# A re-planned order of work for a whole decoder layer on eight cores, with its values projected in one run

## The diff under test

The plan is made anew. It keeps a running time, estimates when each PSUM bank comes free, gives a job the bank that opens first, and takes a unit or side work by which of the two can start and which stream is behind. Each engine but TensorE gets its own order of the list, by a lag per kind of step. The order of a macro step's projections changes: the first head pair's keys, then r, then all eight value tiles in one run (TMW holds one weight for it), then the second to fourth pairs' keys. Converted tokens of the later steps are made ahead, beside earlier work, stored in DRAM (h_s) and loaded back in three transfers per step. The halo's attention is spread over the side work of the last stage. The feed-forward of one step is interleaved with the output projection of the next, with six instead of four row tiles (TK); t = 2's output projection and feed-forward up to half of the down projection stand beside attention and no longer in the tail. In the last step w_down is read once into the keys' and values' space, and its rows are finished one after another. In gated linear attention the four KE products are dropped, and the factor is applied to the state update.

```diff
+JOB_US = 2.972
+UNIT_US = 1.5
+UNIT_MIN_US = 3.662
+AHEAD = 0.03
...
+PAUSE_US = {'dX': 13.0, 'hT': 12.0, 'hX': 10.0, 'fD': 1.0}
...
-FM_NAMES = ["LR", "GK0", "GK1", "GQ0", "GQ1", "Q0", "Q1", "Q2", "Q3", "K0", "K1", "K2", "K3"]
+FM_NAMES = ["LR", "GK0", "GK1", "GQ0", "GQ1", "Q0", "K0", "K1", "Q1", "K2", "K3", "Q2", "Q3"]
...
+    def ready(self, step):
+
+        n_jobs = len(all_jobs(step))
+        t = sorted(self.open_at[b] for b in self.allowed)[n_jobs - 1] if n_jobs else 0.0
+        if step in PAUSE:
+            before, us = PAUSE[step]
+            t = max(t, self.at[self.pos[before]] + us)
+        return t
+
+    def add(self, step, weight=0.0, jobs=()):
+        self.now = max(self.now, self.ready(step))
+        end = self.now + weight * JOB_US
         for key in jobs:
-            if banks is None:
-                b = self.allowed[self.rot % len(self.allowed)]
-                self.rot += 1
-            else:
-                b = banks[jobs.index(key)]
+            b = min(self.allowed, key=lambda x: (self.open_at[x], self.used[x]))
             self.bank[key] = b
             self.cnt[key] = self.used[b]
             self.used[b] += 1
-        self.cum += weight
+            self.open_at[b] = 1e9 if key[0] == "fd" else end + hold(key)
+        self.now = end
         self.pos[step] = len(self.items)
         self.items.append(("S", step))
+        self.at.append(self.now)
+        if step[0] == "fU":
+            for x in range(len(FGROUPS[step[1]][step[2]])):
+                self.open_at[self.bank[("fd", step[1], step[2], x)]] = end + 1.0 + 0.8 * (x + 1)
 
     def it(self, n):
+        self.now = max(self.now, self.last_it + UNIT_MIN_US)
+        self.last_it = self.now
         self.items.append(("I", n))
+        self.at.append(self.now)
+        self.now += UNIT_US
+
+    def order(self, lag):
+
+        late = [t + (lag.get(x[1][0], 0.0) if x[0] == "S" else 0.0) for x, t in zip(self.items, self.at)]
+        return [self.items[i] for i in sorted(range(len(late)), key=lambda i: (late[i], i))]
...
+def macro(t):
+
+    out = []
     if t == 0:
+        out += [[("cv", 0)], [("cv", 1)], [("cvh",)], [("cv", 2)]]
+    for hf in range(2):
+        out += [[("fm", t, n, hf)] for n in ("LR", "GK0", "GK1")]
+    out += [[("tm", t, "GV", j)] for j in range(8)]
+    for n in ("GQ0", "GQ1", "Q0"):
+        out.append([("fm", t, n, 0)])
         if t == 0:
+            out.append([("hfm", n)])
+    out += [[("fm", t, "K0", 0)], [("fm", t, "K0", 1)]]
+    for j in range(4):
+        out.append([("tm", t, "R", j), ("sr", 4 * t + j), ("srm", 4 * t + j)])
+    if t == 0:
+        out.append([("hr",), ("hsr",), ("hsrm",)])
+    for hf in range(2):
+        out += [[("tm", t, "V", 4 * hf + j)] for j in range(4)]
+    out += [[("fm", t, "K1", 0)], [("fm", t, "K1", 1)], [("fm", t, "Q1", 0)]]
+    if t == 0:
+        out.append([("hfm", "Q1")])
+    out += [[("fm", t, "K2", 0)], [("fm", t, "K2", 1)]]
+    for hf in range(2):
+        out += [[("fm", t, "K3", hf)]]
+        if t < 3:
+            out.append([("hl", t + 1, hf)])
+    for n in ("Q2", "Q3"):
+        out.append([("fm", t, n, 0)])
         if t == 0:
+            out.append([("hfm", n)])
+    if t < 3:
+        out.append([("hl", t + 1, 2)])
     return out
 
 
...
+def f_rows(t, gi):
+
+    out = []
+    for g in (gi, gi + 1):
+        for c in range(11):
+            out.append(("fD", t, g, c))
+            if g == 0 and t < 3 and c % 3 == 1:
+                out.append(("dW", t + 1, c // 3))
+        out.append(("fU", t, g))
+        for j in sorted({j for j, _ in FGROUPS[t][g]}):
+            if all(any((j, hf) in x for x in FGROUPS[t][:g + 1]) for hf in range(2)):
+                out += [("fS", t, j), ("fR", t, j), ("fN", t, j), ("fW", t, j)]
     return out
 
...
+    def with_ahead(t, groups, seen=0):
+
+        if t == 3:
+            return groups
+        out, k = [], 0
+        for i, g in enumerate(groups):
+            want = (i + 1) * 24 // len(groups)
+            if g[0][0] == "hl":
+                want = max(want, 8 * (g[0][2] + 1))
+            while k < want:
+                out.append([("hc", 24 * (t + 1) + k)])
+                k += 1
+            out.append(g)
+        return out
+
+    c0 = cut(0, ("tm", 0, "V", 1))
+    pre, rest = macros[0][:c0], macros[0][c0:]
+    macros[0] = with_ahead(0, rest)
+    for t in (1, 2):
+        macros[t] = with_ahead(t, macros[t])
+    cuts = [0] + [cut(t, ("fm", t, "K3", 1)) for t in (1, 2, 3)]
+    stages = [macros[t][cuts[t]:] + macros[t + 1][:cuts[t + 1]] for t in range(3)]
+    last = list(macros[3][cuts[3]:])
+
+    sizes = [len(g) for g in stages] + [len(last)]
+    total = sum(sizes)
+    k, seen, mixed = 0, 0, []
+    for g in stages + [last]:
+        n = len(g)
+        want = NPREP if g is last else (seen + n) * NPREP // total
+        mixed.append(spread(g, prep[k:want]))
+        k, seen = want, seen + n
+    stages, last = mixed[:3], mixed[3]
+
     hs = h_steps()
...
+    last = spread(last, [[x] for x in hs[:hs.index(("hF",))]])
+    last.append([("sw",)])
+    last += [[x] for x in [("dL", 0)] + [("dW", 0, q) for q in range(4)] + hs[hs.index(("hF",)):] + [("dK", 0, j) for j in range(4)] + d_rows(0, 0) + d_rows(0, 2)]
+    tail = []
+    for t in range(4):
+        part = [("dX", t, kc) for kc in range(8)] + e_steps(t)
+        if t == 3:
+            es = part[8:]
+            part = part[:8]
+            for i, x in enumerate(es):
+                part.append(x)
+                if i % 9 == 5 and i // 9 < 6:
+                    part.append(("wk", i // 9))
+            part += f_rows(3, 0) + f_rows(3, 2)
+            tail += part
+            break
+        part += ([("dL", t + 1)] if t < 2 else []) + [("dK", t + 1, 0), ("dK", t + 1, 1)]
+        part += f_rows(t, 0)
+        if t == 2:
+            last += [[x] for x in part]
+            tail += [("dL", 3)] + d_rows(3, 0) + [("dK", 3, 2), ("dK", 3, 3)] + d_rows(3, 2) + f_rows(2, 2)
+        else:
+            part += d_rows(t + 1, 0) + [("dK", t + 1, 2), ("dK", t + 1, 3)]
+            part += f_rows(t, 2)[:12] + d_rows(t + 1, 2) + f_rows(t, 2)[12:]
+            last += [[x] for x in part]
+    stages.append(last)
+    tail = [[x] for x in tail]
...
+    for g in pre:
+        put(g)
+    pl.allowed = [6, 7]
+    pl.it(-1)
+    pl.it(0)
+    n = 0
+    for t, groups in enumerate(stages):
+        units = [i for i, u in enumerate(UNITS) if u.t == t]
+        weights = [max(sum(step_weight(s) for s in g), 0.02) for g in groups]
+        total, used, k, x = sum(weights), 0.0, 0, (1 if t == 0 else 0)
+        while k < len(groups) or x < len(units):
+            n = units[0] + x
+            if x < len(units) and n + 3 < NU and any(s not in pl.pos for s in needs(UNITS[n + 3])):
+                side = True
+            elif k >= len(groups):
+                side = False
+            else:
+                held = any(s[0] == "dL" and n - 1 < LAST_OF[4 * s[1] + 3] + 4 for s in groups[k])
+                at_side = max([pl.now] + [pl.ready(s) for s in groups[k]])
+                at_unit = max(pl.now, pl.last_it + UNIT_MIN_US)
+                share_u, share_s = x / len(units), used / total
+                if held:
+                    side = False
+                elif x >= len(units):
+                    side = True
+                elif share_s <= share_u:
+                    side = not (at_side > pl.now + SIDE and at_unit < at_side and share_u < share_s + AHEAD)
+                else:
+                    side = at_unit > pl.now + SIDE and at_side < at_unit and share_s < share_u + AHEAD
+            if side:
+                put(groups[k])
+                used += weights[k]
+                k += 1
+            else:
+                pl.it(n)
+                x += 1
+    for n in range(NU, NU + 4):
+        pl.it(n)
+    pl.allowed = list(range(8))
+    pl.tail_at = len(pl.items)
+    for g in tail:
+        put(g)
     return pl
...
+ACT_ITEMS, DVE_ITEMS, POOL_ITEMS, SP_ITEMS = [PL.order(x) for x in (ACT_LAG, DVE_LAG, POOL_LAG, SP_LAG)]
...
+        def load_x(i):
+
+            if i >= 26:
+                e.wait_ge(sm["cv_d"] if i % 2 == 0 else sm["cv_p"], 12 + (i - 24) // 2)
+            e.dma_start(out=XT[i % 2], in_=xt_d[i // 8, i % 8]).then_inc(ring("ld_xt", i % 2), 16)
+
+        def keep_h(i):
+            e.wait_ge(sm["cv_d"] if i % 2 == 0 else sm["cv_p"], 13 + (i - 24) // 2)
+            e.dma_start(out=H_S[i // 8 - 3, :, i % 8, :], in_=XB[i % 2]).then_inc(ring("st_h", i % 2), 16)
+
+        def load_h(t, r):
+
+            load = 3 * t + r
+            for x in range(2):
+                e.wait_ge(ring("st_h", x), 16 * (4 * (load + 1) - 12))
+            for key in ((("tm", t - 1, "R", 3), ("fm", t - 1, "Q3", 0)) if r == 2 else
+                        (("tm", t - 1, "V", 4 * r + 3), ("fm", t - 1, "K3", r))):
+                e.wait_ge(full[B[key]], K[key] + 1)
```

(224 more changed lines are left out.)

328 lines of the change are left out of this document (147 added, 181 removed), and 4 rows, old and new, of the table sem_names.

## The computation

```python
mod = c_act @ w_ada[l] + b_ada[l]
shift_a, scale_a, gate_a, shift_f, scale_f, gate_f = jnp.split(mod[:, None, :], N_MOD, axis=-1)
h = x * (1.0 + scale_a) + shift_a
y = hybrid_mixer(h, ...)
x = layer_norm(DEEPNORM_ALPHA * x + (1.0 + gate_a) * y, ln1_g[l], ln1_b[l])
h = x * (1.0 + scale_f) + shift_f
y = conv_glu_ffn(h, ...)      # (silu(causal conv(h @ w_gate)) * (h @ w_up)) @ w_down
x = layer_norm(DEEPNORM_ALPHA * x + (1.0 + gate_f) * y, ln2_g[l], ln2_b[l])
...
# stick-breaking attention, s < t:
#   o_t = sum_s beta_ts * prod_{s<j<t} (1 - beta_tj) * v_s,  beta = sigmoid(q.k / sqrt(d))
# gated linear attention, in chunks:
#   S_t = diag(a_t) S_{t-1} + k_t^T v_t,  o_t = q_t S_t
```

## Baseline

| | |
|---|---|
| time, median of 3 (lowest to highest) | 2463.76 us (2458.2 to 2464.0) |
| profiled execution, span of the slowest core | 2468.0 us |
| spans of the eight cores | 2433.7 to 2468.0 us |
| TensorE matmul busy | 1519.6 us (62%) |
| VectorE busy | 1348.0 us (55%) |
| ScalarE busy | 1084.3 us (44%) |
| GpSimd busy | 683.1 us (28%) |
| mean granted TensorE clock, slowest core | 0.791 |

### One profiled run, no edit

One profiled execution on the slowest core, in us unless ns is written; L12 is line 12 of the kernel. 1 busy time (PEld: TensorE's weight loads), 2 busy tenths in 40 slices (PEclk: granted clock), 3 DMA queues, 4 the chain that ended last, 5 costly groups with the idle time before them and its releaser, 6 DMA issues.

```text
span 2468.0 us, 34544 instructions; the slowest of 8 cores (2433.7 to 2468.0 us)
## 1 busy us (share of the span) xinstructions
PE 1519.6 (62%) x9159; PEld 723.8 (29%) x9320; DVE 1348.0 (55%) x2644; ACT 1084.3 (44%) x1557; POOL 683.1 (28%) x535
## 2 busy tenths in 40 slices
PE   1795388535766358753445677784577835963783
PEld 1343133322333223332222333331233313421331
DVE  4345255643546545654236686664778525824753
ACT  0023164422754337543544596863589701500330
POOL 2100365344533334211002222103211033304323
PEclk9785597767987569876557798996899978986897
DMA  9420453224422354213000465343122442523332
GB/s 256 77 50 22 121 124 85 74 75 114 95 58 58 103 137 101 76 58 133 3 4 9 104 127 103 99 139 122 47 70 71 120 159 87 153 77 135 108 107 85
DMA packets 125152, 231.23 MB, mean 94 GB/s; under 512 B 25299, under 2 KB 35332, under 8 KB 121894
## 3 DMA queue, kind: packets, MB, share of 16 engines
q1 hardware_dynamic: 105110, 187.72, 24.3%
q0 software_dynamic: 19280, 37.10, 9.7%
q10 hardware_dynamic: 576, 4.19, 0.6%
HBM read 233.91 MB, written 32.15 MB: 108 GB/s over the span
## 4 chain that ended last, share of the span: by engine, by line
PE 33%; DVE 24%; issue 14%; DMA 11%; POOL 9%; ACT 7%; DVEq 1%; SPq 1%; ACTq 0%; POOLq 0%
PE PP L734 28%; POOL ARENA L1867 6%; DVE ARENA L1355 5%; DVE OACC L1352 5%; DVE ARENA L1352 5%; DMA ARENA<-xt 4%; PE PP L738 4%; DVE ARENA L1349 4%; ACT ARENA L1155 2%; ACT ES L1155 2%; POOL ARENA L1925 2%; ACT WT L1155 1%; DMA KT<-w_ada 1%; DMA ARENA<-wfm 1%; DMA ARENA<-wd_s 1%
## 5 line engine op out<-in xcount | busy, mean ns | idle before, releaser
L734 PE MATMUL PP<-ARENA 128*128 128x512 bf16 (+4 forms) x4306 | 995.2, 382 | 269.2 <-POOL ARENA L1908 110.6
L1867 POOL TENSOR_TENSOR ARENA<-ARENA 128x512 f32<-128x512 f32 (+2 forms) x286 | 446.7, 1566 | 1157.4 <-ACT ARENA L1155 304.5
L734 PEld LDWEIGHTS PP<-ARENA 128*128 128x128 bf16 (+3 forms) x4408 | 422.4, 104 | 807.1 <-issue 483.3
L1155 ACT ACTIVATE ES<-PP 128x1024 f32<-128x1024 f32 (+3 forms) x320 | 285.7, 893 | 399.8 <-PE PP L738 206.5
L1155 ACT ACTIVATE WT<-PP 128x1024 bf16<-128x1024 f32 (+3 forms) x320 | 285.4, 892 | 88.8 <-PE PP L738 88.3
L1155 ACT ACTIVATE SP<-ES 128x1024 bf16<-128x1024 f32 (+3 forms) x320 | 296.7, 927 | 0.1
L1155 ACT ACTIVATE ARENA<-ARENA 128x512 f32<-128x512 f32 (+1 forms) x330 | 207.6, 629 | 155.2 <-DVE ARENA L1352 130.0
L1352 DVE TENSOR_TENSOR OACC<-OACC,FA 128x512 f32<-128x512 f32 (+3 forms) x304 | 216.2, 711 | 32.9 <-DVE FA L1349 1.7
L734 PE MATMUL PP<-QT,KT 64*128 64x512 bf16 (+3 forms) x640 | 130.1, 393 | 154.8 <-ACT WT L1155 152.8
L1352 DVE TENSOR_TENSOR OACC<-OACC,PP 128x512 f32<-128x512 f32 (+3 forms) x304 | 183.4, 603 | 31.6
L734 PE MATMUL PP<-VA,WT 128*128 128x65 bf16 x2176 | 132.4, 204 | 103.5 <-DVE OACC L1352 89.9
(11 more groups left out here) (99 smaller groups left out, 1285.5 us busy)
## 6 DMA issues: line engine op xcount, KB each, us to landing
ARENA<-wd_s SPq DMA_DIRECT2D x132, 256.0 KB, 2.9
ARENA<-xt SPq DMA_DIRECT2D x80, 256.0 KB, 2.7
ARENA<-wg_s SPq DMA_DIRECT2D x66, 256.0 KB, 2.7
ARENA<-wu_s SPq DMA_DIRECT2D x66, 256.0 KB, 2.7
ARENA<-w_ada SPq DMA_DIRECT2D x64, 256.0 KB, 2.9
ARENA<-wfm POOLq DMA_DIRECT2D x48, 256.0 KB, 5.0
ARENA<-wtm POOLq DMA_DIRECT2D x12, 1024.0 KB, 9.4
ARENA<-w_down SPq DMA_DIRECT2D x44, 256.0 KB, 3.1
```

The source lines that it names most:

```text
L734: return e.matmul(out, lhsT=lhsT, rhs=rhs, start=start, stop=stop)
L1155: return e.activation(out=out, in_=in_, func=func, bias=bias, scale=scale)
L1867: return e.tensor_tensor(out=out, in0=in0, in1=in1, op=op)
```

## On the chip

The kernel now needs 12.3% less time.

| | before | after |
|---|---|---|
| time, median | 2463.28 us (4 runs) | 2159.45 us (4 runs) |
| lowest to highest | 2458.2 to 2464.0 | 2155.23 to 2195.19 |
| ratio to before | 1 | 0.8768, 95% interval 0.8752 to 0.8785 |
| profiled span, slowest core | 2468.0 us | 2156.8 us |
| TensorE, VectorE busy | 1519.6, 1348.0 us | 1526.0, 1340.0 us |

What follows compares the result with a forecast made beforehand. No engine's busy time was taken to set the end; outside well mixed stretches one shared order makes TensorE wait. The sum was 2464 - 100 - 68 - 80 - 10 = 2206 us, 8 times in 10 between 2090 and 2350 us.

Steps and rivals of the forecast that it cites:

- the halo's place: Halo's attention and neighbourhood, 73.41 us of TensorE in 170 us: at the mixed rate it takes 102 us, 68 us saved.
- the engines' own orders: All engines: one shared order makes TensorE wait outside well mixed stretches; new orders per engine got no price of their own.
- Conversions at the start of t = 1, 2 and 3: Start of three steps: made ahead, 50 us each of x transfers leave the chain; 100 us counted of 150.
- The tail: Output projection, LayerNorm and feed-forward: t = 2's beside attention, t = 3's projection overlapping the earlier down projection; 80 us saved.
- The last rows' LayerNorms: End of the kernel: the last rows' LayerNorms start one after another, some 10 us saved.
- the doubt: Whole stretch: least known was whether two side banks and the new orders per engine hold the mixed rate.
- the rival: VectorE, ScalarE, GpSimd: wrong lags cost 1 us for each of 320 attention units, ending at 2526 us; chance of slower 0.07.
- Values in one run: Value projections: one run only keeps one weight resident longer, in itself worth little.
- The mixed rate of before: Well mixed attention and side work: 143.54 us of TensorE in 200, the rate used to price the halo's attention.

## Afterwards

### Why the prediction was right in its number, and where its sum was wrong

The main cause: three parts of the new plan take out idle time, and what they are worth adds up. With the conversions of the later tokens in runs again the kernel took 2263.2 us (104 us lost), with one order for all engines 2269.7 us (110 us), with feed-forward and output projection in turn and t = 2's feed-forward back in the tail 2253.6 us (94 us), against 2159.5 us with all in place; with all three undone it took 2495.7 us, not faster than the 2463.3 us of before. The engines' busy times stayed the same within 8 us. The time of 2206 us was forecast, 47 us too high and inside the range. That it came so near is luck in part: the sum had 68 us for the halo's place, which is worth next to nothing, and nothing for the engines' own orders, which are worth 110 us.

- Conversions at the start of t = 1, 2 and 3 made ahead, priced at 100 us, as transfers of x would leave the chain. The mechanism was right: in the chain that ended last these transfers went from 110 to 33 us, VectorE's waits for them from 138.0 to 24.0 us, and with the conversions back in runs 104 us were lost, 99 of them in front of the point where the last projection is done and the buffers are switched. That this agrees with the 100 us proves little: the undone variant still sends the tokens through DRAM, and its three conversion stretches last 122 us more than before.
- The tail, priced at 80 us for t = 2's output projection and feed-forward beside attention and t = 3's projection beside the down projection in front of it. The direction was right. With the feed-forward and projection in turn and t = 2's feed-forward in the tail 94 us were lost. But that variant keeps t = 2's output projection beside attention, and it also undoes the interleaving of the earlier steps, which was not priced, so that what this step alone was worth is open. The last rows' LayerNorms, priced at 10 us, gave 21 by the traces: from the last matmul to the end 35.5 us before and 14.2 us after.
- The halo, priced at 68 us: this step failed. It took the sparse stretch (73.41 us of TensorE in 170 us before) for a matter of place, and assumed that the work would run at the rate of the best mixed stretch once it was spread. Put back behind the switch in one run, the kernel took 2165.9 us against 2158.6 us spread, not to be told apart. Spread, the halo still has 53.82 us of TensorE in 87 us at a clock of 0.62: by then only few projections are left to stand between its steps. What did get shorter around the halo is not its place: TensorE's wait of 18.4 us for the halo's mask is gone since the mask is loaded early, and its matmuls take 84 us in one run where they took 110 before, and 104 with the three parts undone.
- The engines' own orders had no term in the sum: this is its second failed step. The prediction named the one shared order as what makes TensorE wait, but priced only places, and the orders came in as the doubt and, in the rival, as lags so badly guessed that the kernel would end at 2526 us. They gave 110 us. With one order for all, ScalarE waited 307.2 us for side matmuls instead of 209.2, and TensorE 273.4 us for attention's weights instead of 158.4. The rival did not come about. GpSimd's order is in fact TensorE's in both kernels, as all its lags are 0; the gain comes from lags of 0.5 to 6.6 us on a few kinds of step of the other engines.
- Values in one run, priced at nothing: right. Two runs gave 2161.1 us.
- The mixed rate of before, used to price the halo, is no ceiling: 143.54 us of TensorE in 200 became 163.57 us, and the mean granted clock rose from 0.791 to 0.855. The clock is low where TensorE idles (0.54 in a conversion stretch of the kernel before, with 8.62 us busy of 46) and at its upper level, 2.4 GHz, where it never does (1.00, with 30.00 us busy of 30, in the feed-forward with the steps in turn). The Trainium skill, page "TensorE: Matmul & The Clock Gate", section "What's actually happening", calls a throttled array the default, which activity releases; these rows agree.

What stays open: the three parts cost 336 us together against a gain of 304 us, so that with them undone the kernel is some 32 us slower than before. Its last attention unit starts 127 us later than before, and what follows is 99 us shorter. The way of the tokens through DRAM is a likely reason for the first (a step's conversions take 83 to 105 us against 45 to 50 us), and t = 2's output projection, still out of the tail, for the second; neither was tried alone. The choice of the PSUM bank that opens first, w_down read once, the dropped products and the mask's early load weren't taken out one by one either.

### What to carry to other kernels

Where no engine is full, look for stretches in which the busiest engine is sparse, and price each by the work in it at the rate of a well mixed stretch, but only if other work is really left to mix with it at the new place. Ask separately whether one program order suits all engines: a read of a matmul's result that is written where the matmul stands makes its engine wait, with attention's work behind it, and moving some such reads 1 to 7 us later in that engine's order alone was worth as much here (110 us) as a new staging (104 and 94 us). Undoing the parts together as well as one by one tells whether they overlap; what the rest is worth it tells only if what is left is the old kernel in every other way, and here it was not.

### What the runs showed that was not expected

- Asking which of a unit and side work can start was worth only some 20 us over strict shares (2179.0 against 2159.5 us), while the orders per engine taken from the same estimated times were worth 110 us.
- The kernel got faster with more traffic: the DMA queues moved 255.89 MB instead of 231.23, and the transfers of x took 4.8 us from issue to landing (median) instead of 2.7, while their part of the chain that ended last fell from 110 to 33 us.
- Eight cores in the dense feed-forward had the full granted clock. With the steps in turn, all eight show 1.00 from 1910 to 1940 us, with 138 to 141 matmuls of 512 columns each; 141 in 30.00 us are 213 ns each.
